# Seven block products in place of eight for gate and up pairs of the feed-forward parts of a two-layer hybrid decoder step

## Chip, cores and metric

The kernel runs on one core of a Trainium2 chip. The metric is the device time of one execution in microseconds, the median of the runs.

## What is computed

One inference step of a two-layer decoder, for a prompt of 512 tokens and 8 samples of one token, which share all weights. The 520 tokens are columns of one matrix of width 1024. Each layer is: half a feed-forward part (FFN), a mixer (layer 0: gated linear attention and gated DeltaNet; layer 1: stick-breaking attention and RG-LRU), half an FFN. So there are four FFNs:

```python
def half_ffn(x, g, w_gate, w_up, w_down):
    h = rmsnorm(x, g)
    return 0.5 * ((jax.nn.silu(h @ w_gate) * (h @ w_up)) @ w_down)
```

`w_gate` and `w_up` are 1024 x 2816, `w_down` 2816 x 1024, all fp32.

## The kernel before

It is written by engine, with semaphores placed by hand; each engine runs its list in order. All activations lie feature-major: `xT` is 8 tiles of 128 features x 520 tokens, and one matmul takes 260 of the tokens (HALF), so that a product of 520 columns fills two PSUM banks, a "pair"; there are four pairs. To keep fp32 accuracy every operand is split into a high part in the reduced format fp32r and the remaining low part, and each product is three: high x high, high x low, low x high.

The work of TensorE outside the mixers' inner parts is a list of **units** (`unit`, `step`, L2120 to L2138). A unit takes one 128-column tile of a weight matrix over 8 tiles of k (1024 rows): 8 x 3 x 2 = 48 matmuls. An FFN (`ffn_in`, `ffn_down`) is 44 units for gate and up, alternately, and 24 units for down (three k parts of 8, 8 and 6 tiles for each of the 8 output tiles): 3168 matmuls.

Around a unit the other engines do this:
- SP loads its 512 KB of weights into one of two places of `stage`, once the two splits that read that place are done (`unit_free`, L471).
- ScalarE writes the high part to one of four slots of `whi` (`split`, L765, L771), VectorE the low part (`split`, L1349, L1356), each three units ahead (`LOOKAHEAD`), when the unit that last used the slot is done.
- For a gate unit VectorE multiplies the result by `rstd`, the norm's factor, out of PSUM (`take`, L1393), and ScalarE applies SiLU (L813). For an up unit VectorE does the same multiplication, then the product of both (L1419); ScalarE writes its high part to `act_h` (L816), VectorE its low part (L1422).
- For a down tile VectorE adds half the result to `xT` (`update`, L1433); ScalarE squares it and writes the high part of the next stage's input `hh`, VectorE its low part `hl` and the sum of squares `ssum` (`square`, `add_square`).

What TensorE waits for in an FFN is `lo_ready` for the weights, and `gate_read` or `up_read` for the pair:

```python
if not peeled:
    pe.wait_ge(up_read if up else gate_read, n - 1)
...
unit(b + q, b + 4 * t + q, h_hi_tile, h_lo_tile, KD, pair(q), True, True,
```

## Time and profile before

| | |
|---|---|
| median of 3 runs | 2231.39 us (2229.24 to 2231.44) |
| the profiled execution: its time / its span | 2230.26 us / 2228.7 us |
| mean granted TensorE clock | 0.99 of full speed |
| busy: TensorE / VectorE / ScalarE | 2174.9 / 1067.8 / 769.9 us |
| HBM read / written | 188.52 / 8.05 MB |

The profile is of one execution of its own; all sums below are made in its microseconds from the start of the span. PE is TensorE, PEld its weight loads, DVE VectorE, ACT ScalarE, SP the queue of transfers, POOL GpSimd. Matmuls overlap, so the mean duration of one (283 ns) is longer than its share of a back-to-back stretch; the pitch is the length of such a stretch divided by its count.

### The profile page before, as it was taken

How to read it: one execution, taken by the hardware profiler on the slowest of the kernel's cores; microseconds unless marked ns; L12 is line 12 of the kernel's file. 1: busy time of each engine (PE TensorE's matmuls, PEld its weight loads, DVE VectorE, ACT ScalarE, POOL GpSimd, SP SyncE). 2: the span in 40 equal slices, each digit the busy share in tenths (PEclk: the TensorE clock that was granted, in tenths of full speed). 3: DMA queues.
4: the chain of work that ended last, by engine and by line, in shares of the span. 5: the costliest groups of instructions: out<-in, count | busy, mean ns of one | idle time of the engine just before them, and what ended most of it. 6: DMA issues, size and time to landing. Idle time of an engine off the chain costs nothing.

```text
span 2228.7 us, 41911 instructions
## 1 busy us (share of the span) xinstructions
PE 2174.9 (98%) x18340; PEld 2115.3 (95%) x18340; DVE 1067.8 (48%) x1536; ACT 769.9 (35%) x1060; POOL 66.8 (3%) x140
## 2 busy tenths in 40 slices
PE   7999999999988999999999999999999999999998
PEld 7999999998887899999999999999997599999997
DVE  5444433586555544444334444433568545444332
ACT  5222222344244442222223222222357633222222
POOL 0000000100110000000000000000102300000000
PEclk9999999999998999999999999999999999999999
DMA  4333333433200323333333333333324323333231
GB/s 135 99 87 94 93 90 86 115 89 82 77 7 2 100 87 94 94 87 93 95 88 95 89 92 96 91 88 98 100 67 143 125 76 104 87 95 95 88 92 59
DMA packets 355286, 199.15 MB, mean 89 GB/s; under 512 B 10070, under 2 KB 350194, under 8 KB 355096
## 3 DMA queue, kind: packets, MB, share of 16 engines
q1 hardware_dynamic: 346768, 174.49, 27.3%
q0 software_dynamic: 6160, 19.84, 3.1%
q8 instruction: 145, 2.38, 0.5%
q10 hardware_dynamic: 2176, 2.15, 0.3%
q14 instruction: 37, 0.30, 0.0%
HBM read 188.52 MB, written 8.05 MB: 88 GB/s over the span
## 4 chain that ended last, share of the span: by engine, by line
PE 93%; DVE 4%; ACT 2%; issue 1%; DMA 0%; ACTq 0%; DVEq 0%
PE PS L2136 84%; PE PS L2244 4%; PE PS L2784 1%; PE PS L2703 1%; PE PS L2717 0%; PE PS L2686 0%; DVE X L1681 0%; PE PS L2151 0%; PE PS L2769 0%; PE PS L2706 0%; PE PS L2589 0%; PE PS L2312 0%; DVE wlo L1356 0%; DMA prow_f<-in_ln_ffn 0%; DVE skX L1960 0%
## 5 line engine op out<-in xcount | busy, mean ns | idle before, releaser
L2136 PE MATMUL PS<-hh,whi 128*128 128x260 f32 x3600 | 729.4, 284 | 3.1 <-DVE hl L2059 1.8
L2136 PE MATMUL PS<-hh,wlo 128*128 128x260 f32 x3600 | 726.0, 283 | 0.0
L2136 PE MATMUL PS<-hl,whi 128*128 128x260 f32 x3600 | 725.0, 283 | 0.0
L1356 DVE TENSOR_TENSOR wlo<-stage,whi 128x1024 fp32r<-128x1024 f32 x337 | 412.3, 1223 | 471.2 <-ACT whi L771 467.6
L2136 PEld LDWEIGHTS PS<-hh,whi 128*128 128x128 f32 x3600 | 556.4, 189 | 6.0 <-DVE small L1495 1.5
L2136 PEld LDWEIGHTS PS<-hh,wlo 128*128 128x128 f32 x3600 | 555.6, 189 | 0.0
L2136 PEld LDWEIGHTS PS<-hl,whi 128*128 128x128 f32 x3600 | 554.2, 188 | 0.0
L771 ACT ACTIVATE whi<-stage 128x1024 fp32r<-128x1024 f32 x337 | 352.9, 1049 | 282.4 <-PE PS L2136 270.6
L2136 PE MATMUL PS<-act_h,whi 128*128 128x260 f32 x1408 | 284.0, 283 | 0.0
L2136 PE MATMUL PS<-act_h,wlo 128*128 128x260 f32 x1408 | 283.2, 282 | 0.0
L2136 PE MATMUL PS<-act_l,whi 128*128 128x260 f32 x1408 | 282.5, 282 | 0.0
L1393 DVE SCALAR_TENSOR_TENSOR tmp<-PS,rstd 128x520 f32<-128x520 f32 x176 | 123.1, 700 | 290.3 <-PE PS L2136 287.5
L2136 PEld LDWEIGHTS PS<-act_l,whi 128*128 128x128 f32 x1408 | 217.3, 188 | 0.0
L2136 PEld LDWEIGHTS PS<-act_h,whi 128*128 128x128 f32 x1408 | 216.8, 188 | 0.0
L2136 PEld LDWEIGHTS PS<-act_h,wlo 128*128 128x128 f32 x1408 | 216.7, 188 | 0.0
L816 ACT ACTIVATE act_h<-tmp 128x520 fp32r<-128x520 f32 x88 | 56.2, 638 | 412.8 <-DVE tmp L1419 412.8
L813 ACT ACTIVATE tmp<-tmp 128x520 f32<-128x520 f32 x88 | 56.4, 641 | 287.2 <-DVE tmp L1393 287.2
L783 ACT ACTIVATE tmp<-xT 128x520 f32<-128x520 f32 x48 | 30.7, 639 | 196.2 <-DVE xT L1433 196.2
L1422 DVE TENSOR_TENSOR act_l<-tmp,act_h 128x520 fp32r<-128x520 f32 x88 | 61.6, 700 | 62.1 <-ACT act_h L816 62.1
L1433 DVE SCALAR_TENSOR_TENSOR xT<-PS,xT 128x520 f32<-128x520 f32 x48 | 33.6, 700 | 96.8 <-PE PS L2136 96.8
L1419 DVE TENSOR_TENSOR tmp<-tmp 128x520 f32<-128x520 f32 x88 | 61.6, 700 | 3.0
L1372 DVE SCALAR_TENSOR_TENSOR hl<-xT,prm,hh 128x520 fp32r<-128x520 f32 x40 | 30.4, 760 | 53.1 <-ACT hh L785 53.1
(427 smaller groups left out, 1554.1 us busy)
## 6 DMA issues: line engine op xcount, KB each, us to landing
stage<-in_ffn_w_gate SPq DMA_DIRECT2D x88, 512.0 KB, 3.8
stage<-in_ffn_w_up SPq DMA_DIRECT2D x88, 512.0 KB, 3.8
stage<-in_ffn_w_down SPq DMA_DIRECT2D x64, 512.0 KB, 3.7
stage<-in_w_in_e SPq DMA_DIRECT2D x28, 512.0 KB, 3.8
stage<-in_ffn_w_down SPq DMA_DIRECT2D x32, 384.0 KB, 3.4
stage<-in_w_in_o SPq DMA_DIRECT2D x20, 512.0 KB, 3.7
stage<-in_w_out_e SPq DMA_DIRECT2D x8, 512.0 KB, 3.7
stage<-in_w_out_o SPq DMA_DIRECT2D x8, 512.0 KB, 3.7
```

Source lines behind the costliest of these rows:

```text
L771: act.activation(whi[:, s % SPLIT_SLOTS, :], stage[:, s % STAGE_SLOTS, :], ACT.Copy)\
L783: act.activation(tmp[:, slot, :], tile(xT, m), ACT.Square).then_inc(sq_ready, 1)
L813: act.activation(tmp[:, a, :], tmp[:, a, :], ACT.Silu).then_inc(gate_ready, 1)
L816: act.activation(act_h[:, bass.ds(2 * t + a, 1), :].rearrange("p a b -> p (a b)"), tmp[:, 2 + a, :], ACT.Copy).then_inc(act_hi, 1)
L1356: dve.tensor_tensor(wlo[:, slot, :], stage[:, s % STAGE_SLOTS, :], whi[:, slot, :].bitcast(F32), ALU.subtract).then_inc(lo_ready, 1)
L1372: dve.scalar_tensor_tensor(out=tile(hl, m), in0=tile(xT, m), scalar=prm[:, bass.ds(m + NORM_PRM[k], 1)], in1=tile(hh, m).bitcast(F32), op0 ...
L1393: return dve.scalar_tensor_tensor(out=dst, in0=psum, scalar=scale, in1=two(rstd[:]), op0=ALU.mult, op1=ALU.mult)
L1419: dve.tensor_tensor(tmp[:, 2 + a, :], tmp[:, a, :], tmp[:, 2 + a, :], ALU.mult)\
L1422: dve.tensor_tensor(tile(act_l, 2 * t + a), tmp[:, 2 + a, :], tile(act_h, 2 * t + a).bitcast(F32), ALU.subtract).then_inc(act_lo, 1)
L1433: dve.scalar_tensor_tensor(out=x, in0=psum, scalar=scale, in1=x, op0=ALU.mult, op1=ALU.add)\
L2136: mm = pe.matmul(psum[:, half, :], w, x(k)[:, half * HALF:(half + 1) * HALF], start=first and w is hi and x is rhs_hi, stop=last and w is lo)
L2244: return pe.matmul(out, w, x, start=True, stop=True)
```

## The change

In an FFN the gate and up units are taken in pairs of tiles, 2 x 128 columns, and 11 pairs follow each other. A pair's product is a 2 x 2 block matrix: output tile (first, second) by k tiles (even, odd) by token half. In place of the eight block products of a plain pair, `MODES` makes some of them a **group** ("S") of seven, after the Winograd form: gates of pairs 2 to 10, and ups of pairs 3, 5, 7, 9. Pairs 0 and 1 and the other ups stay units ("P"). A block product is 4 k tiles x 3 = 12 matmuls of 260 columns into one bank.

A group's 1 MB of weights is loaded into one half of a stage of twice the size (`stage`, `stage_x`). From it come four batches of split weights: `a` (the first tile as loaded; its k even and k odd halves serve P1 and P2), `b` (the second tile's odd half, P4), `c` and `d` (sums and differences, which VectorE makes in place in the stage, two behind `a`'s low part and two behind `b`'s; P5, P6 and P3, P7). Combinations of x, `ht_h` and `ht_l`, are made in pairs 0 and 1 (`head`): ScalarE writes `xb` and `ht_h`, VectorE four sums of 260 columns and `ht_l` for each of four tiles. The seven products are added up by VectorE (`add`): U2 = P1 + P6, C11 = P1 + P2, V = U2 + P5, C12 = V + P3, U3 = U2 + P7, C22 = U3 + P5, C21 = U3 + P4; ScalarE first copies P1 out of its bank. A group uses banks 0 to 3, and P3, P7 and P4 go to the banks of P6, P1 and P2; units of the same part use pairs 2 and 3. `rstd` is no longer applied to up results but to the down result.

The FFN has two chunks, pairs 0 to 5 and 6 to 10; behind each comes its share of the down product, each of 8 output tiles in two pieces. So every output tile is added to `xT` twice, now by two instructions (`update_down`). `plan_load` and `plan_batch` assign places and slots when the program is written (four slots of 8 k tiles, two of 4); `ahead(done, last)` makes all batches whose slot is free after event `done`, up to batch `last`, and `reach` waits for an event.

```diff
-LOOKAHEAD = 3
 SPLIT_SLOTS = 4
 STAGE_SLOTS = 2
 UNIT = 8
+
+CHUNKS = ((0, 6), (6, 11))
+MODES = ("PP", "PP") + ("SP", "SS") * 4 + ("SP",)
+HEAD = 2
+DOWN_PAIRS = (2, 3, 1, 0, 2, 1, 0, 3)
+DOWN_ORDER = [(0, 0), (1, 0), (0, 1), (1, 1)] + [(m, p) for m in range(2, 8) for p in range(2)]
+ORDER = ("P1", "P6", "P2", "P5", "P3", "P7", "P4")
+PRODUCTS = {"P1": ("a", 0), "P2": ("a", 1), "P3": ("d", 1), "P4": ("b", 0), "P5": ("c", 0), "P6": ("c", 1), "P7": ("d", 0)}
 LN_EXP = "natural_log_exp_and_others"
 
 
 
...
+def ffn_events(chunks=CHUNKS, modes=MODES):
+
+
+    events, group = [], 0
+    for c, (t0, t1) in enumerate(chunks):
+        for t in range(t0, t1):
+            for up in range(2):
+                if modes[t][up] == "S":
+                    events.extend(("prod", group, which, t, up) for which in ORDER)
+                    group += 1
+            for n in (2 * t, 2 * t + 1):
+                events.extend(("unit", n, up) for up in range(2) if modes[t][up] == "P")
+        events.extend(("piece", c, m, p) for m, p in DOWN_ORDER)
+    return events
 
 
...
+                    for kind, slots, first, last, tiles in (("a", range(4), "P1", "P2", 8), ("b", (4, 5), "P4", "P4", 4),
+                                                            ("c", range(4), "P6", "P5", 8), ("d", range(4), "P3", "P7", 8)):
+                        BY_FIRST[f, g, kind] = plan_batch(kind, load, slots, at[first] - 1, at[last], GROUPS * f + g, tiles)
...
+            for m, p in DOWN_ORDER:
+                done = event_done(f, ("piece", c, m, p))
+                k0, k1 = part_of(c, p)
+                load = plan_load(phase, ("piece", k0, k1, m), 1, False)
+                slots = (4, 5) if p else range(4)
+                BY_FIRST[done - 1] = plan_batch("unit", load, slots, done - 1, done, tiles=k1 - k0)
...
+                def group_step(g, which, t, up, done, late):
+
+                    own = BY_FIRST[f, g, "a"].n + (6 if MODES[t][1] == "P" else 4)
+                    q = GROUPS * f + g
+                    if which == "P1":
+                        if late:
+                            high(late.pop())
+                        reach(done)
+                        if q:
+                            act.wait_ge(block_sum, BLOCK_SUMS * (q - 1) + C11_SUM)
+                        act.activation(snapT[:, 2, :], PS[:, banks_of(q)["P1"], 0:HALF], ACT.Copy).then_inc(p1_copied, 1)
+                        ahead(done, own - 1)
+                    elif which == "P2":
+                        ahead(done, own)
+                    elif which == "P5":
+                        ahead(done, own + 1)
+                    elif which == "P3":
+                        ahead(done, own + 2)
+                        half_of(2 * t, up)
+                    elif which == "P7":
+                        ahead(done, own + 3)
+                    elif which == "P4" and up:
+                        late.append(2 * t + 1)
+                    elif which == "P4":
+                        silu(2 * t + 1)
...
+                if batch.kind in ("a", "b"):
+                    half = (stage if batch.load.quarter < 2 else stage_x)[:]
+                    k = half.rearrange("p s (k n) -> p (s k) n", n=2 * P)
+                    a11, a21 = k[:, 0::2, 0:P], k[:, 0::2, P:2 * P]
+                    a12, a22 = k[:, 1::2, 0:P], k[:, 1::2, P:2 * P]
+                    if batch.kind == "a":
+                        dve.wait_ge(lo_ready, batch.n + 1)
+                        sum_of(batch, 0, a11, a11, a21, ALU.subtract)
+                        sum_of(batch, 1, a21, a21, a22, ALU.add)
+                    else:
+                        dve.wait_ge(lo_ready, batch.n + 1)
+                        sum_of(batch, 2, a22, a22, a11, ALU.subtract)
+                        sum_of(batch, 3, a12, a12, a22, ALU.subtract)
+                made[0] += 1
...
+                def product(n, up_of):
+
+                    dve.wait_ge(gate_ready, base + n + 1)
+                    if up_of is None:
+                        up_of = two(tmp[:, 2 + n % 2, :])
+                    elif base + n >= 2:
+                        dve.wait_ge(act_lo, base + n - 1)
+                    dve.tensor_tensor(two(tmp[:, 2 + n % 2, :]), two(tmp[:, n % 2, :]), up_of, ALU.mult)\
+                       .then_inc(prod_ready, 1)
...
+                        product(n, pair(2 * (n % 2) + 1))
+                        dve.wait_ge(t_act, X_TURNED + 2 * (KP * f + n) + 2)
+                        dve.tensor_tensor(ht_l[:, :, n, :], snapT[:], ht_h[:, :, n, :].bitcast(F32), ALU.subtract)\
+                           .then_inc(t_dve, 1)
+                        low(n)
+                        if n == 1:
+                            zero_sum(s + 1)
...
+                def half_of(n, up, q):
+
+                    dve.wait_ge(block_sum, BLOCK_SUMS * q + (C21_SUM if n % 2 else C12_SUM))
+                    if up:
+                        product(n, None)
+                    else:
+                        dve.tensor_tensor(tmp[:, n % 2, :], tmp[:, n % 2, :], rstd[:], ALU.mult).then_inc(gate_read, 1)
+
+                def add(q, number, out, in0, in1, of_own=0):
+
+                    if of_own:
+                        dve.wait_ge(block_sum, BLOCK_SUMS * q + of_own)
+                    dve.tensor_tensor(out, in0, in1, ALU.add).then_inc(block_sum, 1)
+
+                def group_step(g, which, t, up, done, late):
+
+                    q = GROUPS * f + g
+                    own = BY_FIRST[f, g, "a"].n + (6 if MODES[t][1] == "P" else 4)
+                    bank = {w: PS[:, n, 0:HALF] for w, n in banks_of(q).items()}
+                    u2, u3, p1 = (snapT[:, n, :] for n in range(3))
+                    (c11, c12), (c21, c22) = ([tmp[:, a + 2 * up, h * HALF:(h + 1) * HALF] for h in range(2)] for a in range(2))
+                    if which == "P1":
+                        if late:
+                            low(late.pop())
+                        ahead(done, own - 1)
+                    elif which == "P2":
+                        reach(done)
+                        if q:
+                            dve.wait_ge(block_sum, BLOCK_SUMS * q)
+                        dve.wait_ge(p1_copied, q + 1)
+                        add(q, U2_SUM, u2, p1, bank["P6"])
+                        if base + 2 * t >= 2:
+                            dve.wait_ge(act_lo if up else prod_ready, base + 2 * t - 1)
+                        add(q, C11_SUM, c11, p1, bank["P2"])
+                        ahead(done, own)
+                    elif which == "P5":
+                        ahead(done, own + 1)
+                    elif which == "P3":
+                        reach(done)
+                        add(q, V_SUM, c12, u2, bank["P5"], U2_SUM)
+                        add(q, C12_SUM, c12, c12, bank["P3"], V_SUM)
+                        half_of(2 * t, up, q)
+                        ahead(done, own + 2)
+                        if up:
+                            low(2 * t)
+                    elif which == "P7":
+                        reach(done)
+                        add(q, U3_SUM, u3, u2, bank["P7"])
+                        dve.wait_ge(act_lo if up else prod_ready, base + 2 * t)
+                        add(q, C22_SUM, c22, u3, bank["P5"], U3_SUM)
+                        ahead(done, own + 3)
+                    elif which == "P4":
+                        reach(done)
+                        add(q, C21_SUM, c21, u3, bank["P4"])
+                        half_of(2 * t + 1, up, q)
+                        if up:
+                            late.append(2 * t + 1)
...
+            def update_down(s, f, c, m, done):
+
+                reach(done)
+                psum, y, x = pair(DOWN_PAIRS[m]), two(tmp[:, 2 + m % 2, :]), two(xT[:, m, :])
+                dve.scalar_tensor_tensor(out=y, in0=psum, scalar=0.5, in1=two(rstd[:]), op0=ALU.mult, op1=ALU.mult)\
+                   .then_inc(x_part, 1)
+                dve.wait_ge(x_part, 3 * KD * f + (2 * KD + m if c else 2 * m) + 1)
...
+            def block_product(batch, at, x_hi, x_lo, bank, alone):
+
+                hi, lo = (slot_w(batch.slot, low) for low in (False, True))
+                for j in range(KP):
+                    c = (j if alone else 2 * j + at) * P
+                    for n, (w, x) in enumerate(((hi, x_hi), (hi, x_lo), (lo, x_hi))):
+                        mm = pe.matmul(PS[:, bank, 0:HALF], w[:, c:c + P], x[:, j, :], start=j == 0 and n == 0,
+                                       stop=j == KP - 1 and n == 2)
+                mm.then_inc(unit_done, 1)
...
+                def group_product(g, which, t, up):
+
+                    q = GROUPS * f + g
+                    kind, at = PRODUCTS[which]
+                    batch = BY_FIRST[f, g, kind]
+                    if g == 0 and which == "P1":
+                        pe.wait_ge(t_dve, 5 * KP * (f + 1))
+                        pe.wait_ge(gate_read, base + 2 * HEAD - 1)
+                        pe.wait_ge(prod_ready, base + 2 * HEAD - 1)
+                    if t == CHUNKS[1][0] and not up and which == "P1":
+                        pe.wait_ge(x_part, part + 2 * 7)
+                    older = {"P1": C12_SUM, "P6": U3_SUM, "P2": C22_SUM, "P5": C21_SUM}
+                    newer = {"P3": U2_SUM, "P4": C11_SUM}
+                    if which == "P7":
+                        pe.wait_ge(p1_copied, q + 1)
+                    elif which in newer:
+                        pe.wait_ge(block_sum, BLOCK_SUMS * q + newer[which])
+                    elif q:
+                        pe.wait_ge(block_sum, BLOCK_SUMS * (q - 1) + older[which])
+                    pe.wait_ge(lo_ready, batch.n + 1)
+                    bank = banks_of(q)[which]
+                    buf = {"P1": (0, 0), "P2": (0, 1), "P3": (0, 2), "P4": (1, 3), "P5": (1, 0), "P6": (1, 1), "P7": (1, 2)}
+                    turned, of = buf[which]
+                    x_hi, x_lo = ((ht_h, ht_l) if turned else (hb_h, hb_l))
+                    block_product(batch, at, x_hi[:, of], x_lo[:, of], bank, kind == "b")
```

The rows below are of VectorE's list, each with what it waits for (`unit_done` counts units and products, `hi_ready` high parts, `block_sum` the sums U2 to C21). First the list before, in the middle of an FFN: five rows for a pair of units.

```order
L1393 SCALAR_TENSOR_TENSOR tmp<-PS,rstd 128x520 [waits act_lo,unit_done]
L1419 TENSOR_TENSOR tmp<-tmp 128x520 [waits gate_ready,up_read]
L1422 TENSOR_TENSOR act_l<-tmp,act_h 128x520 [waits act_hi]
L1356 TENSOR_TENSOR wlo<-stage,whi 128x1024 [waits unit_done,hi_ready]
L1393 SCALAR_TENSOR_TENSOR tmp<-PS,rstd 128x520 [waits prod_ready,unit_done]
```

Up result, product, low part of the activation, low part of a weight tile, gate result; another low part of a weight tile follows.

Now the change, the gate group of pair 3, the first pair with both parts grouped, from the end of its product P2 on (L1730 is a sum of products, L1604 a low part of weights, L1596 a sum of weights).

```order
L1730 TENSOR_TENSOR snapT<-snapT,PS 128x260 [waits p1_copied,block_sum,unit_done]
L1730 TENSOR_TENSOR tmp<-snapT,PS 128x260 [waits prod_ready]
L1604 TENSOR_TENSOR wlo<-stage,whi 128x1024 [waits unit_done,hi_ready]
L1596 TENSOR_TENSOR stage<-stage 128x4x128 [waits lo_ready]
L1596 TENSOR_TENSOR stage<-stage 128x4x128 [waits sums]
L1604 TENSOR_TENSOR w4l<-stage,w4h 128x512 [waits unit_done,hi_ready]
L1596 TENSOR_TENSOR stage<-stage 128x4x128 [waits sums,lo_ready]
L1596 TENSOR_TENSOR stage<-stage 128x4x128 [waits sums]
L1730 TENSOR_TENSOR tmp<-snapT,PS 128x260 [waits block_sum,unit_done]
L1730 TENSOR_TENSOR tmp<-tmp,PS 128x260 [waits block_sum]
L1724 TENSOR_TENSOR tmp<-tmp,rstd 128x520 [waits block_sum]
L1604 TENSOR_TENSOR wlo<-stage,whi 128x1024 [waits unit_done,hi_ready]
```

U2 and C11 come first; then, for the next group, batch a with two sums of weights and batch b with two; then V and C12 of this group, its first multiplication by `rstd`, and batch c of the next. U3, C22, batch d, C21 and a second multiplication follow.

The up group of the same pair runs the same list with products in place of the multiplications. Its last part, and the first rows of the next pair (gate group, plain ups), from C12 on:

```order
L1730 TENSOR_TENSOR tmp<-tmp,PS 128x260 [waits block_sum]
L1680 TENSOR_TENSOR tmp<-tmp 128x520 [waits gate_ready,block_sum]
L1604 TENSOR_TENSOR wlo<-stage_x,whi 128x1024 [waits unit_done,hi_ready]
L1670 TENSOR_TENSOR act_l<-tmp,act_h 128x520 [waits act_hi]
L1730 TENSOR_TENSOR snapT<-snapT,PS 128x260 [waits unit_done]
L1730 TENSOR_TENSOR tmp<-snapT,PS 128x260 [waits block_sum,act_lo]
L1604 TENSOR_TENSOR wlo<-stage_x,whi 128x1024 [waits unit_done,hi_ready]
L1730 TENSOR_TENSOR tmp<-snapT,PS 128x260 [waits unit_done]
L1680 TENSOR_TENSOR tmp<-tmp 128x520 [waits gate_ready,block_sum]
L1670 TENSOR_TENSOR act_l<-tmp,act_h 128x520 [waits act_hi]
L1604 TENSOR_TENSOR wlo<-stage,whi 128x1024 [waits unit_done,hi_ready]
L1730 TENSOR_TENSOR snapT<-snapT,PS 128x260 [waits p1_copied,block_sum,unit_done]
```

The last row is U2 of the next pair's gate group; ahead of it stand the low part of this pair's second activation tile and the low part of the first plain up tile's weights. From U2 to U2 this list has 17 rows for the gate group and 20 for the up group.

## Rows read from the trace of the kernel before

**Rows 1.** The page: busy time, share of span and instructions of each engine.
```profile
PE 2174.9 (98%) x18340; PEld 2115.3 (95%) x18340; DVE 1067.8 (48%) x1536; ACT 769.9 (35%) x1060; POOL 66.8 (3%) x140
```
**Rows 2.** Chain that ended last (start us, us, what): three FFNs.
```profile
34.25 380.47 PE PS L2136 x3168
...
807.29 380.46 PE PS L2136 x3168
...
1188.62 380.46 PE PS L2136 x3168
```
**Rows 3.** Busy by stretch: length, PE, PEld, DVE, ACT, POOL, clock, DMA share, GB/s.
```profile
1188.00:1569.00 381.00, 381.00 (x3172) 380.92 (x3171) 160.89 (x181) 109.79 (x133) 5.62 (x13) 1.00 0.32 93
```
**Rows 4.** Chain, 1705 to 1725 us: attention matmuls (x counts two for one).
```profile
1710.36 2.30 PE PS L2717 x8
1712.66 2.13 PE PS L2686 x6
```
**Rows 5.** Groups by line and shape: busy us, mean ns | idle before.
```profile
L1356 DVE TENSOR_TENSOR wlo<-stage,whi 128x1024 fp32r<-128x1024 f32 x337 | 412.3, 1223 | 471.2 <-ACT whi L771 467.6 <-issue 3.5
...
L1419 DVE TENSOR_TENSOR tmp<-tmp 128x520 f32<-128x520 f32 x88 | 61.6, 700 | 3.0
...
L1731 DVE TENSOR_TENSOR prE<-prE 128x512 f32<-128x512 f32 x4 | 2.8, 693 | 0.1
...
L1684 DVE TENSOR_TENSOR X<-X,PS 128x256 f32<-128x256 f32 x4 | 1.7, 422 | 1.1 <-PE PS L2244 1.0
...
L771 ACT ACTIVATE whi<-stage 128x1024 fp32r<-128x1024 f32 x337 | 352.9, 1049 | 282.4 <-PE PS L2136 270.6 <-DMA stage<-in_w_in_e 5.1 <-DMA stage<-in_w_in_o 3.5
L813 ACT ACTIVATE tmp<-tmp 128x520 f32<-128x520 f32 x88 | 56.4, 641 | 287.2 <-DVE tmp L1393 287.2
...
L1000 ACT ACTIVATE T<-PS 128x256 f32<-128x256 f32 x20 | 6.5, 375 | 2.8 <-PE PS L2244 2.7
```
**Rows 6.** Instructions of VectorE in order of time: start us, us, what.
```profile
1684.12 0.69 DVE L1393 SCALAR_TENSOR_TENSOR prO<-PS,rstd 128x520 f32<-128x520 f32 x1
1684.73 0.69 DVE L1926 TENSOR_TENSOR rgR<-rgA 128x520 f32<-128x520 f32 x1
1685.46 0.70 DVE L1927 SCALAR_TENSOR_TENSOR rgR<-rgR,rgT 128x520 f32<-128x520 f32 x1
```
**Rows 7.** Instructions of ScalarE in order of time, inside an FFN.
```profile
151.09 0.64 ACT L816 ACTIVATE act_h<-tmp 128x520 fp32r<-128x520 f32 x1 [4.91 <-DVE tmp L1419]
151.64 1.04 ACT L771 ACTIVATE whi<-stage 128x1024 fp32r<-128x1024 f32 x1
```
**Rows 8.** Instructions of TensorE around a wait for VectorE.
```profile
1609.90 0.41 PE L2136 MATMUL PS<-hh,wlo 128*128 128x260 f32 x2
1611.20 1.33 PE L2244 MATMUL PS<-prO,wrg 128*128 128x260 f32 x5 [0.88 <-DVE prO L1393]
```
**Rows 9.** The instruction of VectorE between them.
```profile
1610.35 0.70 DVE L1393 SCALAR_TENSOR_TENSOR prO<-PS,rstd 128x520 f32<-128x520 f32 x1 [3.38 <-PE PS L2136]
```
**Rows 10.** Chain, 27 to 34 us: sums of squares, each on the last.
```profile
28.26 0.71 DVE ssum L2095
...
29.07 0.71 DVE ssum L2095
```
**Rows 11.** The page: DMA issues of the gate weights, KB each, us to landing.
```profile
stage<-in_ffn_w_gate SPq DMA_DIRECT2D x88, 512.0 KB, 3.8
```
**Rows 12.** Busy by stretch, as rows 3, in the DeltaNet part.
```profile
680.00:700.00 20.00, 17.92 (x429) 16.51 (x426) 13.27 (x31) 9.64 (x32) 0.00 (x0) 1.00 0.01 3
700.00:720.00 20.00, 15.80 (x213) 14.42 (x209) 11.89 (x34) 6.46 (x22) 0.00 (x0) 0.75 0.00 1
```
**Rows 13.** TensorE's waits, 680 to 700 us: total us, times, longest.
```profile
PE PS L2244 <- DVE X L1681: 2.1, 2, 1.4
```
**Rows 14.** TensorE's waits, 700 to 720 us.
```profile
PE PS L2244 <- DVE cutB L1688: 3.4, 1, 3.4
```

More of the change, by code:

```diff
@@ L20 @@
 from contextlib import ExitStack
+from dataclasses import dataclass
 import concourse.bass as bass
@@ L531, in mix_e, with tiles4 @@
+            def tiles4(phase, skip, w, column, first, last):
+                for q in range(4 * first, 4 * last):
+                    fetch(LOADS[phase][skip + q], w[:, :, (q - 4 * first) * P + column:(q - 4 * first + 1) * P + column])
             def mix_e():
@@ L835, in _, with link @@
+            chain = [0]
+            def link(ins):
+                chain[0] += 1
+                ins.then_inc(act_chain, 1)
             chain = [0]
@@ L1363, in zero_sum, with ahead, reach @@
+            def ahead(done, last=None):
+                while made[0] < len(BATCHES) and BATCHES[made[0]].free <= done and (last is None or made[0] <= last):
+                    make()
+            def reach(done):
+                assert all(batch.first >= done for batch in BATCHES[made[0]:made[0] + 16])
+                dve.wait_ge(unit_done, done)
             def zero_sum(k):
```

662 lines of the change are left out of this document (412 added, 250 removed).

## The prediction

> **What bounds the kernel now.** I read the engine totals first, then the chain that ended last, then one feed-forward stage (FFN), then the single instructions. TensorE is busy for 98% of the span, VectorE for 48%, ScalarE for 35% [rows 1]. In the chain the three FFNs that stand whole in it are one piece each, 3168 matmuls in 380.46 us [rows 2]: TensorE waits for nothing there, and a matmul of 260 columns costs 380.46 / 3168 = 0.1201 us. Over the same stretch VectorE is busy 160.89 of 381 us and ScalarE 109.79, at a granted clock of 1.00 [rows 3]. So removed matmuls shorten the path one for one, as long as nobody makes TensorE wait. The times below are set against the profiled execution (2230.26 us); the median of the runs shown is 1.1 us above it. A measurement can tell a change from none at about 0.2%, 4.5 us.
>
> **What goes.** A pair of tiles as plain units is 2 x 48 = 96 matmuls; as a group it is 7 products of 12, 84. Each FFN has 13 groups (nine gate, four up), so 4 x 13 x 12 = 624 matmuls go: 624 x 0.1201 = **-74.9 us**. A product lasts 12 x 0.1201 = 1.441 us, a group 10.09, a unit 5.765. I call a tile pair with only its gates grouped SP (180 matmuls, 21.6 us) and one with both grouped SS (168, 20.2 us).
>
> Does a matmul of a product cost the same? A product adds into one bank, while a unit alternates between two. The nearest rows are the attention's: L2717 adds 1280 columns into one bank in 2.30 us, L2686 puts 1152 columns into three banks in 2.13 us [rows 4], 1.80 against 1.85 ns a column. I take no difference; 2% either way on 4368 such matmuls would be 10 us.
>
> **What VectorE gets.** Durations from rows of the same shape [rows 5]: low half of a weight tile 1.22 us (L1356); 520 columns 0.70 (L1419); 512 columns, for the sums of weights and the half-size low part, 0.69 (L1731); 256 columns with one operand in PSUM, for the sums of products, 0.42 (L1684). A gate group is 7 product sums, 3 low halves and a half-size one, 4 weight sums and 2 multiplications by rstd: 2.94 + 3.66 + 0.69 + 2.76 + 1.40 = 11.45 us, against 10.09 on TensorE. An SP pair adds 2 low halves and 4 instructions of 520 columns: 16.7 us against 21.6. An SS pair is 2 x 11.45 + 1.40 = 24.3 against 20.2. Over SP and SS together TensorE still has the longer sum (41.8 against 41.0), so the totals do not decide; the order does.
>
> **The order.** VectorE takes its instructions in order, and in each group the low halves and sums of the *next* group stand between the sums that free this group's banks. P3 waits for the sum U2, the next P1 for C12, the next P6 for U3, the next P2 for C22. I follow VectorE from the end of P2 in the gate group of an SS pair, where it has just been waiting, to the U2 of the next SP group, for which that group's P3 waits: 38 instructions, namely 15 product sums, 7 low halves, 2 half-size ones, 8 weight sums, 6 of 520 columns: 6.30 + 8.54 + 1.38 + 5.52 + 4.20 = 25.9 us.
>
> To this come the steps between rows. An instruction that needs nothing new starts 0.08 us before the end of its predecessor's row (1684.12 + 0.69, next at 1684.73), one that needs its predecessor's result 0.04 after it (1684.73 + 0.69, next at 1685.46) [rows 6]. By the waits in the order 17 are of the first kind and 16 of the second: -1.4 + 0.6. VectorE then waits four times for ScalarE, whose 520 columns take 0.64, a whole high half 1.05, 256 columns from PSUM 0.375 [rows 5], a next one starting 0.55 after a start [rows 7]. Before the second U2: the SiLU that follows the last rstd multiplication stands ahead of the copy of P1, 0.04 + 0.55 + 0.38 + 0.04 = 1.0. Before the next low half: 0.2. At the next SP group: the late high part of the activation, 0.7, and behind it the copy of P1 and the unit's high half, 0.55. Together 2.45. From TensorE to VectorE: the last two matmuls start at 1609.90, so a next would at 1610.14, and VectorE starts at 1610.35 [rows 8, 9], 0.21; back, 1611.05 to 1611.20, 0.15.
>
> Sum: 25.9 - 1.4 + 0.6 + 2.45 + 0.36 = 27.9. In the same stretch TensorE has 15 products (P5, P3, P7, P4, a whole group, P1, P6, P2, P5), 21.6 us. It stands **6.3 us** in each SS-to-SP passage; I expect it as waits of about 0.8 each before the up group's P1 and P6, then 1.5, 1.4 and 1.8 before P1, P6 and P3 of the SP group. In the SP pair VectorE catches up (two units, 11.5 us, with four instructions to do) and the next SS starts clean. An FFN has three such passages (the SS pairs 3, 7 and 9): 12 x 6.3 = **+75.6**.
>
> Both ends of this price: with every follower 0.08 early and ScalarE always in time it is 25.9 - 2.6 + 0.36 - 21.6 = 2.1 us (+25 in all); with every follower 0.10 late, as in the chain of ssum (0.71 long, one each 0.80) [rows 10], it is 25.9 + 3.3 + 2.45 + 0.36 - 21.6 = 10.4 (+125). I take 6.3, since the neighbours in an FFN are those of [rows 6], two or three Vector instructions in a row.
>
> Here a rule bears on the sum. The Trainium skill, VectorE: DVE Perf Modes, section The DRAIN you can't avoid, says that a semaphore between chained Vector instructions costs nothing extra. The trace differs, 0.12 us for each dependence [rows 6]; by the rule the 16 dependent ones would gain 1.9 us a passage and the whole would come out 23 us lower.
>
> Other waits that are added:
> - The SS pair before the down product of the first chunk (pair 5): the first two of these waits alone. Up to C12 it is 0.21 + 1.68 + 1.22 + 0.69 + 2.76 - 0.12 + 0.15 = 6.6 against 4 products, 5.8; from there to U3 0.70 + 1.22 + 0.42 - 0.12 = 2.2 against P1, 1.44. Together 1.6; 4 x 1.6 = **+6.4**. Ends: 0, with all followers early, and 3.
> - The first group waits for the last `ht_l` (1040 columns, 1.24 by L1356's row plus 16 elements), which VectorE does after the product of the unit that has just ended: 0.21 + 0.62 + 1.24 + 0.15 = 2.2; 4 x 2.2 = **+8.9**. Below: 0, if it were done before that unit's end; nothing in the order allows it.
> - After the last down product, two instructions of 520 columns in place of one: **+0.7**; in the other three FFNs the next stage's first unit covers it (5.0 us for its first seven k steps, against some 3.9 for the chain of five instructions that the eighth waits for).
>
> At nothing: the combinations of x in the head (VectorE some 10 us at the fullest of the four tiles, under 11.5 of two units; beyond that the excess is paid); the second update of the down product (3.4 us under 8.65 a tile in the first chunk, 4.6 under 7.2 in the second); ScalarE (5.4 us a group under 10.09); SP's loads. A group's 1 MB goes as one transfer after the half buffer is free. 512 KB land in 3.8 us [rows 11]; at twice that, 7.6 us, it is still earlier than needed, except in the SP group after an SS pair, where up to 5 us of delay falls under its two units. If that cover failed, each of the twelve passages would pay the excess over it.
>
> Sum: 2230.3 - 74.9 + 75.6 + 6.4 + 8.9 + 0.7 = 2247.0; with the 1.1 us to the median, **2248**.
>
> **Rivals.**
> - *The order costs only the difference of the sums.* An SS pair has 24.3 - 0.8 = 23.5 us on VectorE against 20.2: 3.3 us each passage, if ScalarE's waits and the SP group's first low half are hidden. 12 x 3.3 = 40; 2231.4 - 74.9 + 40 + 16 = 2212, faster. For it: VectorE idles 2.2 us early in the SS pair. Against: it idles there because it waits for P2, and cannot take later work forward. The point from which it decides is (74.9 - 16) / 12 = 4.9 us a passage: below that the change wins. 0.2.
> - *The totals decide after all*: VectorE's lag is always absorbed by a neighbouring SP pair, as 41.0 against 41.8 would allow. 2231.4 - 74.9 + 9.6 = 2166. Against it: each P1 waits for the group just before. 0.12.
> - *Waiting on several semaphores costs more.* 20 of the 38 rows name two or three; at 0.10 each 2 us a passage, 2272. The chain of ssum [rows 10] speaks for it, [rows 6] against. 0.12.
> - *A dependence between Vector instructions costs nothing* (16 x 0.12 less): 2225. Against it: the 0.04 after a predecessor's end in [rows 6]. 0.04. (The Trainium skill's rule above would give this.)
> - *The matmul's pitch changes in products*, so that the 624 fewer matmuls are not 74.9 us: 2238 to 2258. 0.02.
>
> A fall of the granted clock I leave out: from 680 to 700 us TensorE waits twice, up to 1.4 us, at 1.00 (2.4 GHz); it fell to 0.75, between the two levels, from 700 to 720, which holds a wait of 3.4 us [rows 12 to 14]. I expect none so long.
>
> **Numbers.** Forecast 0.50: 2248, and by itself 2233 to 2265. For 8 in 10 I leave out the second rival and half of the third: 2203 to 2268. Faster by over 0.2%: 0.2 + 0.12 + most of 0.04 = 0.34; within 0.2%: the forecast's lower edge, 0.10; slower: 0.56.
>
> **What the profile after should show.** 18340 - 624 = 17716 matmuls; FFN pitch 0.1201; in each FFN's SS-to-SP passage five waits of TensorE for VectorE's product sums, 6.3 us together, and one of 2.2 us before the first group; VectorE some 70% busy. If TensorE's waits there are under 4.9 us a passage I am wrong on the side; if they come before other products, or on weights, in the mechanism.

## The result and the profile after

The change is slower: 2263.66 us median of four runs (2261.82 to 2266.73) against 2231.41 (2229.24 to 2233.72), a ratio of 1.0146 with a 95% interval of 1.0128 to 1.0163. Forecast: 2248, range 2203 to 2268. The profiled execution of after took 2265.16 us (span 2263.5, mean clock 0.983), 34.9 more than that of before.

The page's busy times, against [rows 1], and below them TensorE's waits for VectorE inside the FFNs (total us, times, longest):

```profile
PE 2127.6 (94%) x17716; PEld 2052.0 (91%) x17716; DVE 1462.5 (65%) x2332; ACT 889.1 (39%) x1280; POOL 67.5 (3%) x140
```
```profile
PE PS L2520 <- DVE snapT L1730: 40.8, 40, 1.6
PE PS L2520 <- DVE tmp L1730: 23.8, 28, 1.3
PE PS L2520 <- DVE ht_l L1712: 10.1, 4, 4.3
...
PE PS L2499 <- DVE hb_l L1640: 6.9, 3, 2.8
```

17716 matmuls, as forecast; VectorE is busy for 65% of the span, where some 70% was forecast; and TensorE is busy for 47 us less. But it waits: L2520 is a block product, L1730 a sum of products on VectorE, L1712 makes `ht_l`, L1640 the last part of h at the end of an FFN. A whole FFN, to be read against [rows 3] (same columns):

```profile
819.00:1207.00 388.00, 367.97 (x3010) 363.52 (x3009) 260.11 (x381) 140.09 (x189) 0.00 (x0) 1.00 0.31 92
```

TensorE has 20 us of idle time in it where it had none; VectorE is busy 260 us instead of 161. One passage from an SS to an SP pair, on TensorE's instructions in order of time (first us, duration; in brackets the idle time before it and who ended it):

```profile
895.87 0.39 PE L2520 MATMUL PS<-hb_h,whi 128*128 128x260 f32 x1 [0.53 <-DVE tmp L1730]
898.07 0.39 PE L2520 MATMUL PS<-ht_h,whi 128*128 128x260 f32 x1 [0.50 <-DVE snapT L1730]
...
908.27 0.39 PE L2520 MATMUL PS<-hb_h,whi 128*128 128x260 f32 x1 [1.29 <-DVE tmp L1730]
911.08 0.39 PE L2520 MATMUL PS<-ht_h,whi 128*128 128x260 f32 x1 [1.11 <-DVE snapT L1730]
917.30 0.39 PE L2520 MATMUL PS<-hb_h,whi 128*128 128x260 f32 x1 [1.64 <-DVE snapT L1730]
```

These are the five forecast waits, before P1 and P6 of the up group and P1, P6 and P3 of the SP group's gates. The brackets leave out the modelled tail of the last matmul: from start to start, less the pitch, they are 0.69, 0.66, 1.46, 1.27 and 1.79, and the second matmul behind each is another 0.1 late. Together **6.4 us**, where the forecast had 6.3. Over the kernel 28 + 40 such waits hold 23.8 + 40.8 us in brackets; with 68 x 0.26 that is 82.3, against 75.6 + 6.4 = 82.0. On VectorE the stretch from the first U2 to the second:

```profile
889.62 0.42 DVE L1730 TENSOR_TENSOR snapT<-snapT,PS 128x260 f32<-128x260 f32 x1 [2.21 <-PE PS L2520]
...
901.83 0.43 DVE L1730 TENSOR_TENSOR snapT<-snapT,PS 128x260 f32<-128x260 f32 x1 [1.08 <-ACT snapT L1038]
...
914.47 0.70 DVE L1670 TENSOR_TENSOR act_l<-tmp,act_h 128x520 fp32r<-128x520 f32 x1 [0.70 <-ACT act_h L1008]
915.69 1.23 DVE L1604 TENSOR_TENSOR wlo<-stage,whi 128x1024 fp32r<-128x1024 f32 x1 [0.52 <-PE PS L2520]
916.83 0.42 DVE L1730 TENSOR_TENSOR snapT<-snapT,PS 128x260 f32<-128x260 f32 x1
```

889.62 to 917.25 is 27.6 us, where the working gave 25.9 - 1.4 + 0.6 + 2.45 = 27.55; VectorE idles in it for 1.08 + 0.70 + 0.52 = 2.3: the first two for ScalarE; the third, which the working gave to ScalarE's high half, the profile puts down to TensorE (both end at about 915.7).

So the miss of some 16 us is not there. It lies in two places.

**Behind the head.** TensorE's wait for the last `ht_l` in FFN1, forecast at 2.2, is 1.94 in its bracket. But the matmuls behind it start 0.22 us apart instead of 0.12. By stretch (columns as in [rows 3], the clock third from the end):

```profile
70.00:78.00 8.00, 6.80 (x35) 6.80 (x36) 2.98 (x3) 1.97 (x3) 0.00 (x0) 0.57 0.43 133
...
862.00:868.00 6.00, 6.00 (x38) 6.00 (x39) 1.67 (x2) 1.33 (x2) 0.00 (x0) 0.72 0.40 143
866.00:872.00 6.00, 6.00 (x52) 6.00 (x51) 4.56 (x6) 2.73 (x4) 0.00 (x0) 1.00 0.09 12
```

From 862 to 868 us, in FFN1, the granted clock is at its lower level (1.2 of 2.4 GHz) for some 3.5 us; TensorE has no gap, and 38 matmuls stand where the next stretch has 52: 14 x 0.12 = 1.7 us. In FFN0 (70 to 78 us) the wait is 4.3 us and the half-speed piece longer: 6.80 / 0.12 = 57 matmuls would have fitted, 35 are there, 2.6 us.

**At the turn to the next stage.** TensorE's first unit of the next stage, then the two engines that make the last part of h for it:

```profile
1206.97 0.50 PE L2499 MATMUL PS<-hb_h,whi 128*128 128x260 f32 x2 [1.98 <-DVE hb_l L1640]
```
```profile
1194.05 1.06 ACT L960 ACTIVATE whi<-stage 128x1024 fp32r<-128x1024 f32 x1 [4.50 <-DMA stage<-in_ffn_w_up]
1196.00 1.06 ACT L960 ACTIVATE whi<-stage 128x1024 fp32r<-128x1024 f32 x1 [0.89 <-DMA stage<-in_ffn_w_gate]
```
```profile
1197.09 1.23 DVE L1604 TENSOR_TENSOR wlo<-stage,whi 128x1024 fp32r<-128x1024 f32 x1 [0.72 <-ACT whi L960]
1198.24 0.69 DVE L1807 SCALAR_TENSOR_TENSOR tmp<-PS,rstd 128x520 f32<-128x520 f32 x1
...
1202.28 1.22 DVE L1604 TENSOR_TENSOR wlo<-stage,whi 128x1024 fp32r<-128x1024 f32 x1
1203.41 0.69 DVE L1807 SCALAR_TENSOR_TENSOR tmp<-PS,rstd 128x520 f32<-128x520 f32 x1
...
1206.16 0.76 DVE L1640 SCALAR_TENSOR_TENSOR hb_l<-xT,prm,hb_h 128x520 fp32r<-128x520 f32 x1 [1.32 <-ACT hb_h L980]
```

The last down product ended by 1199.7 (the next stage's first matmul starts at 1199.72), but VectorE takes it up (L1807) at 1203.41: the column before it was late, because both engines' lists put the next stage's weight splits ahead of the update, and those waited for their loads.

### The profile page after: what moved, and what is told of

It reads as the page before. It is cut to its first block and busy times, and to the rows that moved or that the text cites. A ratio compares the mean times of both kernels' runs of the same rounds, so it can differ in the third digit from the quotient of the medians.

```text
span 2263.5 us, 42306 instructions
## 1 busy us (share of the span) xinstructions
PE 2127.6 (94%) x17716; PEld 2052.0 (91%) x17716; DVE 1462.5 (65%) x2332; ACT 889.1 (39%) x1280; POOL 67.5 (3%) x140
## 5 line engine op out<-in xcount | busy, mean ns | idle before, releaser
L2499 PE MATMUL PS<-hb_h,whi 128*128 128x260 f32 x1936 | 396.3, 286 | 8.7 <-DVE hb_l L1640 6.9
L2499 PE MATMUL PS<-hb_h,wlo 128*128 128x260 f32 x1936 | 392.6, 285 | 0.0
L2499 PE MATMUL PS<-hb_l,whi 128*128 128x260 f32 x1936 | 391.0, 283 | 0.0
L2499 PEld LDWEIGHTS PS<-hb_h,whi 128*128 128x128 f32 x1936 | 302.1, 190 | 12.6 <-DVE hb_l L1640 7.6
L1604 DVE TENSOR_TENSOR wlo<-stage,whi 128x1024 fp32r<-128x1024 f32 (+1 forms) x209 | 251.5, 1203 | 94.6 <-ACT whi L960 84.8
L2499 PEld LDWEIGHTS PS<-hb_h,wlo 128*128 128x128 f32 x1936 | 300.0, 190 | 0.0
L2499 PEld LDWEIGHTS PS<-hb_l,whi 128*128 128x128 f32 x1936 | 299.1, 189 | 0.0
L960 ACT ACTIVATE whi<-stage 128x1024 fp32r<-128x1024 f32 (+1 forms) x209 | 215.1, 1037 | 173.2 <-DVE stage L1596 91.5
L2520 PE MATMUL PS<-hb_h,whi 128*128 128x260 f32 x624 | 183.5, 294 | 53.5 <-DVE tmp L1730 23.8
L1604 DVE TENSOR_TENSOR wlo<-stage_x,whi 128x1024 fp32r<-128x1024 f32 (+1 forms) x148 | 174.8, 1186 | 50.5 <-ACT whi L960 48.7
L2520 PE MATMUL PS<-ht_h,whi 128*128 128x260 f32 x624 | 180.5, 289 | 21.2 <-DVE snapT L1730 21.2
L2520 PE MATMUL PS<-hb_l,whi 128*128 128x260 f32 x624 | 178.6, 286 | 0.0
L2520 PE MATMUL PS<-hb_h,wlo 128*128 128x260 f32 x624 | 178.4, 286 | 0.0
L2520 PE MATMUL PS<-ht_l,whi 128*128 128x260 f32 x624 | 177.5, 284 | 0.0
L2520 PE MATMUL PS<-ht_h,wlo 128*128 128x260 f32 x624 | 177.3, 284 | 0.0
L1807 DVE SCALAR_TENSOR_TENSOR tmp<-PS,rstd 128x520 f32<-128x520 f32 x64 | 44.7, 698 | 204.0 <-PE PS L2499 204.0
L2520 PEld LDWEIGHTS PS<-hb_h,whi 128*128 128x128 f32 x624 | 119.4, 191 | 62.8 <-DVE tmp L1730 29.5
```

What stands on the lines that cost most here:

```text
L960: act.activation(split_out(batch, False), staged(batch), ACT.Copy).then_inc(hi_ready, 1)
L1604: dve.tensor_tensor(split_out(batch, True), staged(batch), split_out(batch, False).bitcast(F32), ALU.subtract).then_inc(lo_ready, 1)
L1807: dve.scalar_tensor_tensor(out=y, in0=psum, scalar=0.5, in1=two(rstd[:]), op0=ALU.mult, op1=ALU.mult)\
L2499: mm = pe.matmul(psum[:, half, :], w, x(k, half), start=first and w is hi and x is rhs_hi, stop=last and w is lo)
L2520: mm = pe.matmul(PS[:, bank, 0:HALF], w[:, c:c + P], x[:, j, :], start=j == 0 and n == 0, stop=j == KP - 1 and n == 2)
```

## The experiments

**Only gate groups.** Edit:

```
-MODES = ("PP", "PP") + ("SP", "SS") * 4 + ("SP",)
+MODES = ("PP", "PP") + ("SP",) * 9
```

> Nine gate groups per feed-forward part and no up group, so no SS pair. Theory (VectorE's ordered list is longer than TensorE's work in an SS pair, and TensorE pays for it in the passage to the SP pair): twelve passages of 6.3 us and the four waits of 1.6 us before the down pieces go (-82 us), and 4 x 4 lost groups bring back 4 x 4 x 12 matmuls at 0.1201 us (+23.1 us): 2205 us, with no wait of over 0.3 us between the head and the down pieces of a chunk. Rival (each group costs TensorE something by itself, through its banks or its semaphores): only 4 of 13 groups' share of about 25 us per part goes, -31 + 23: 2256 us.

Measured: 2202.61 us (2201.49 to 2203.89), 0.9875 of before (0.9859 to 0.9892). It took 61.1 us off, where the theory said 58.9. Of TensorE's waits for VectorE in the FFNs three kinds are left, in the head and at the turns:

```profile
PE PS L2520 <- DVE ht_l L1712: 10.1, 4, 4.3
...
PE PS L2499 <- DVE hb_l L1640: 6.0, 3, 2.1
...
PE PS L2499 <- DVE xT L1810: 1.9, 2, 1.4
```

The third is new: 1.4 and 0.4 us before the first unit that follows FFN1 and FFN2. Between the head and the turn the nine groups of an FFN cost TensorE no wait; the four up groups cost more than three times what they save (61.1 + 23.1 = 84.2 us against 23.1).

**No sums of weight blocks.** `make()` on VectorE no longer calls `sum_of`, and ScalarE doesn't wait for it:

```
-                if batch.kind == "c":
-                    act.wait_ge(sums, 4 * batch.group + 3)
-                if batch.kind == "d":
-                    act.wait_ge(sums, 4 * batch.group + 4)
...
-                if batch.kind in ("a", "b"):
+                if False:
```

> The four sums of weight blocks of each group are left out, with ScalarE's waits for them; the products are then made from the plain blocks, and the output isn't the reference's. All matmuls, block sums and buffers stay. Theory (VectorE's list): 2.8 us less on VectorE per group, 5.6 per SS pair against a lag that costs 6.3 per passage, so most of the waits inside the chunks go: 2180 to 2195 us, with FFN0's wait before its first group shorter by about 2 us. Rival (latency of the block sums' semaphores, or the banks, set the waits): they stay where they are, 2260 us or more.

Measured: 2196.31 us (2193.66 to 2200.81), 0.9853 of before (0.9837 to 0.9870): 67 us off with the same matmuls, buffers and block sums, and 1 us above the expected range. The waits that are left:

```profile
PE PS L2516 <- DVE snapT L1726: 16.7, 12, 1.5
...
PE PS L2516 <- DVE ht_l L1708: 7.8, 4, 1.9
```

One wait per passage (1.4) in place of five, so it is the length of VectorE's list that TensorE waits for; neither banks nor semaphores by themselves. The second row explains FFN0's long head wait: it fell from 4.3 to 1.9. In the change VectorE makes the sums of the first group in the middle of the head, and from the first gate result to the last product it needs the same time in FFN0 and FFN1 (35.02 to 69.31 us and 825.78 to 859.99). But TensorE ends its units of the head 31.7 us after that first result in FFN0 and 34.0 us after it in FFN1, so in FFN0 VectorE is 2.4 us late for the last product. Rows of the change, FFN0 first:

```profile
59.65 1.42 DVE L1596 TENSOR_TENSOR stage_x<-stage_x 128x512 f32<-128x512 f32 x2
...
69.31 0.69 DVE L1680 TENSOR_TENSOR tmp<-tmp,PS 128x520 f32<-128x520 f32 x1
...
859.99 0.70 DVE L1680 TENSOR_TENSOR tmp<-tmp,PS 128x520 f32<-128x520 f32 x1 [0.34 <-PE PS L2499]
```

The last product of the head is taken up without any idle time in FFN0, but in FFN1 VectorE stands waiting for it.

**The head in another order.** ScalarE makes `xb` before the SiLU, VectorE `ht_l` before the product:

```
-                        silu(n)
...
                         act.activation(xb[:], xT[:, 2 * n, :], ACT.Copy, scale=h_scale(s, 2 * n)).then_inc(t_act, 1)
+                        silu(n)
...
                     ahead(done - 1)
+                    if up:
+                        dve.wait_ge(t_act, X_TURNED + 2 * (KP * f + n) + 2)
+                        dve.tensor_tensor(ht_l[:, :, n, :], snapT[:], ht_h[:, :, n, :].bitcast(F32), ALU.subtract)\
+                           .then_inc(t_dve, 1)
                     reach(done)
```

> In the head, ScalarE makes xb ahead of the silu, and VectorE makes ht_l ahead of the product. Theory: the wait for the last ht_l (2.1 us in three parts, 4.4 in FFN0) goes, -10.7 us; and if the granted clock falls because of that wait, the half-speed matmuls behind it go too (1.7 us in three parts, some 2.8 in FFN0), -18 us in all: 2245 us with the clock at 1.00 in the first groups. Rival (the clock falls for another reason, at the change from 520-wide units to 260-wide groups): 2253 us, and the matmuls of the first P1 still run at half the clock.

Measured: 2251.23 us (2250.59 to 2255.28), 1.0092 of before (1.0075 to 1.0108): 12.4 off. In three FFNs the wait is gone, in FFN0 2.4 us of it stay. The wait, and the stretches that answer to those of the change:

```profile
PE PS L2521 <- DVE ht_l L1688: 2.4, 1, 2.4
```
```profile
70.00:78.00 8.00, 7.29 (x48) 7.29 (x49) 3.95 (x6) 3.03 (x4) 0.00 (x0) 0.79 0.44 133
...
862.00:868.00 6.00, 6.00 (x52) 6.00 (x51) 3.98 (x6) 3.94 (x6) 0.00 (x0) 1.00 0.27 96
```

Where the wait is gone the clock stays at 1.00 with 52 matmuls for 38; where 2.4 us are left it still falls. So the fall goes with the wait, not with the change from 520-wide units to products. The time alone lies nearer the rival's 2253; the rows decide. The expected 18 us counted FFN0's wait as gone too; 3 x (2.1 + 1.7), and in FFN0 1.9 of the wait and 1.1 of the lower clock, make 14.4, 2 us more than was measured.

**Update first at the turn.** For the last two columns of the second chunk:

```
+                        if c and p and m >= 6:
+                            update_down(s, f, c, m, done)
+                            add_square(s + 1, m, m % 2)
                         ahead(done - 1)
-                        if p:
+                        if p and not (c and m >= 6):
```

and the same on ScalarE with `square`.

> At the last two columns of the second chunk's down pieces, VectorE's update and ScalarE's square stand ahead of the next weights' splits. Theory (the two engines' lists put the splits, and the loads they wait for, in front of the update): the 2.0, 2.8 and 2.2 us before the last part of h at the turn of FFN1, FFN0 and FFN2 shrink to 0.5 or so, and some 0.5 each before them: 2255 us. Rival (the chain from the last product to hb_l is that long by itself, or the late weights then hold TensorE instead): 2262 us or more.

Measured: 2254.55 us (2253.56 to 2258.05), 1.0113 of before (1.0096 to 1.0129): 9.1 off. The turn of FFN1 now:

```profile
1203.31 0.51 PE L2504 MATMUL PS<-hb_h,whi 128*128 128x260 f32 x2 [0.32 <-DVE hb_l L1642]
```

0.32 where it was 1.98; over the three turns 6.9 us became 0.9. The other 3 us are the clock again: behind the two longer of these waits (2.8 and 2.2 us, at the turns of FFN0 and FFN2) the change has 0.72, and this run 1.00 (stretches of the change first, then of this run):

```profile
417.00:423.00 6.00, 5.28 (x31) 5.28 (x32) 1.33 (x3) 1.18 (x1) 2.98 (x9) 0.72 0.99 262
1596.00:1602.00 6.00, 5.81 (x32) 5.44 (x33) 0.76 (x3) 3.04 (x4) 0.00 (x0) 0.72 0.10 25
```
```profile
413.00:419.00 6.00, 5.73 (x48) 5.53 (x48) 3.59 (x6) 3.49 (x4) 5.73 (x16) 1.00 0.85 239
1588.00:1594.00 6.00, 5.67 (x44) 5.35 (x43) 2.95 (x5) 5.45 (x7) 3.18 (x5) 1.00 0.60 163
```

**Two of the four weight sums on GpSimd.** The two `sum_of` behind the split of b leave VectorE's list; GpSimd gets a loop over these batches:

```
+            pool.wait_ge(lo_ready, batch.n + 1)
+            pool.wait_ge(sums, 4 * batch.group + 2)
+            pool.tensor_tensor(a22, a22, a11, ALU.subtract).then_inc(sums, 1)
+            pool.wait_ge(sums, 4 * batch.group + 3)
+            pool.tensor_tensor(a12, a12, a22, ALU.subtract).then_inc(sums, 1)
```

> All thirteen groups stay; two of the four sums of weight blocks of each group (those behind the split of b) move from VectorE to GpSimd. Theory (length of VectorE's list): leaving out all four sums took 67 us off, so taking 1.42 of the 2.84 us per group from VectorE takes off about half, 25 to 45 us: 2220 to 2239 us, if GpSimd takes no longer than about 1.5 us for one sum of 128x512 (estimate: its row of 128x512 selects has 0.69 us). Rival (GpSimd is much slower, or slows VectorE while both work, so that the splits of c and d come late): 2264 us or more, with TensorE waiting for the weights of P6 or P3 in place of the block sums.

Measured: 2265.60 us (2263.31 to 2270.22), 1.0167 of before (1.0148 to 1.0185), no gain over the change. The sums by line, then VectorE beside one of them:

```profile
L943 POOL TENSOR_TENSOR stage_x<-stage_x 128x512 f32<-128x512 f32 x36 | 59.6, 1655 | 2.8
L941 POOL TENSOR_TENSOR stage_x<-stage_x 128x512 f32<-128x512 f32 x36 | 46.5, 1290 | 1023.3 <-DVE w4l L1619 1023.3
```
```profile
908.30 1.10 DVE L1691 TENSOR_TENSOR tmp<-tmp 128x520 f32<-128x520 f32 x1
910.01 1.61 DVE L1619 TENSOR_TENSOR wlo<-stage_x,whi 128x1024 fp32r<-128x1024 f32 x1 [0.62 <-ACT whi L975]
```
```profile
912.62 0.39 PE L2531 MATMUL PS<-ht_h,whi 128*128 128x260 f32 x1 [2.60 <-DVE snapT L1741]
```

A sum takes 1.3 and 1.65 us on GpSimd for 0.7 on VectorE, so the high part that needs it comes later (VectorE stands 0.62 for it); and VectorE's own instructions beside it take 1.10 and 1.61 in place of 0.70 and 1.22, so 0.8 of the 1.42 saved are lost here; over the kernel VectorE is busy only 33 us less (1462.5 to 1429.2), where 104 sums of 0.69, 72 us, left its list. In this passage P1 of the SP group waits no longer (1.29 before), but P6 waits 2.60 for 1.11. In all, TensorE's waits for sums of products fell from 68 to 35 and from 82.3 to 73.6 us, tails included; but behind five of the twelve waits of 2.6 us the granted clock fell (last section), which cost some 7.5 us by the starts of the matmuls there. The rival has the time and both its reasons; its sign, waits of TensorE for weights, isn't there: all 35 are for sums of products.

**Three edits together**: gate groups only, the head's and the turn's order.

> Nine gate groups per part, ht_l and xb early in the head, update first at the turn, all three in one. Theory (three separate losses, so their gains add up): 2202.6 - 12.4 - 9.1 = 2181 us, faster than both kernels. Rival (the removed waits shift to each other): 2190 us or more.

Measured: **2178.29 us** (2177.02 to 2178.38), 0.9772 of before (0.9756 to 0.9788): the gains add up to within 3 us, and the version beats before by 2.3%. FFN1 as a stretch:

```profile
796.00:1163.00 367.00, 366.74 (x3058) 366.54 (x3057) 233.23 (x329) 133.35 (x177) 0.00 (x0) 1.00 0.32 96
```

367.0 / 3058 = 0.1200 us per matmul, as before, with 756 of them in products: the pitch is the same there. And 36 groups at 1.44 us are 51.9 us, of which the version shows 51.3.

**The change's thirteen groups, with GpSimd and both orders.**

> Thirteen groups, two of the four weight sums on GpSimd, ht_l and xb early in the head, update first at the turn. Theory: the time of the run with the sums on GpSimd less 12.4 and 9.1 us: 2199 to 2218 us; it beats the nine-group combination (2181 us) only if GpSimd's share takes nearly all the waits of the passages away, which leaving out all four sums did not. Rival (GpSimd holds up the splits): 2240 us or more.

Measured: 2240.68 us (2238.80 to 2245.32), 1.0055 of before (1.0037 to 1.0073). The theory's 2199 to 2218 counted on a gain by GpSimd that did not come; the time is the rival's. Its subtraction holds: 2265.6 - 12.4 - 9.1 = 2244, so the two orders bring much the same here, and GpSimd's share brings nothing.

**SS pairs last in their chunks.** The three edits, with pairs 5 and 10 as SS:

```
+MODES = ("PP", "PP") + ("SP",) * 3 + ("SS",) + ("SP",) * 4 + ("SS",)
```

> As the nine-group combination, but the last pair of each chunk (pairs 5 and 10) is SS, so that no SS pair stands ahead of an SP pair: eleven groups per part. Theory (an SS pair costs TensorE nothing inside itself, and its bill is paid only by a group that follows it; ahead of down pieces it was 1.6 us): 2178.3 - 8 x (5.76 - 1.6) = 2145 us, faster than every kernel so far, with one wait of about 1.5 us before each row of down pieces. Rival (each SS pair costs its 6.3 us wherever it stands): 2178.3 + 8 x 0.5 = 2183 us.

Measured: 2181.59 us (2181.51 to 2183.94), 0.9784 of before (0.9768 to 0.9800). As recorded, the theory's 2145 missed by 37 us, and the rival's 2183 lies close. But the numbers of the expectation have a slip: 5.76 is what four groups save; one saves 12 x 0.12 = 1.44. With it the theory says 2178.3 + 8 x (1.6 - 1.44) = 2179.6, the rival 2178.3 + 8 x (6.3 - 1.44) = 2217. The run stands with the theory, and so do TensorE's rows, two short waits in the up group of the SS pair itself and none of the three others:

```profile
916.60 0.39 PE L2526 MATMUL PS<-hb_h,whi 128*128 128x260 f32 x1 [0.53 <-DVE tmp L1733]
918.81 0.39 PE L2526 MATMUL PS<-ht_h,whi 128*128 128x260 f32 x1 [0.50 <-DVE snapT L1733]
```

But it also shows that an up group gains nothing even in its best place: 1.44 saved, some 1.6 paid inside the pair itself. (That is 1.3 us in all; the run is 3.3 us above the one without SS pairs.)

**Two SS pairs last in their chunks**, pairs 4, 5, 9 and 10, thirteen groups as in the change:

> As the run before it, but the last two pairs of each chunk are SS: thirteen groups per part, as in the change itself, only in other places. Theory: the first of two SS pairs now has a group behind it and hands on its lag, 4 us of VectorE's list over TensorE's 20.2 us and the five waits of a passage; the second SS pair adds its own. Per chunk that gives 5.76 back and takes 6.3: 2145 + 8 x 0.5 = 2149 us, between 2140 and 2160. Rival (a second SS pair behind the first costs much more, since no SP pair lets VectorE catch up): 2165 us or more. Rival (the down pieces absorb it): 2145 - 46 + 13 = 2112 us.

Measured: 2213.91 us (2212.86 to 2214.84), 0.9929 of before (0.9912 to 0.9945). All three recorded numbers carry the same slip: the time is far from the theory's 2149 and from the 2112 of "the down pieces absorb it", and on the side of the rival "much more" (2165 or more). With the slip mended the theory says 2179.6 + 8 x (6.3 - 1.44) = 2218.5, "the down pieces absorb it" 2168, and "much more" would lie above 2218.5. The run stands with the theory, somewhat below it. The second SS pair of a chunk has these waits, after two of 0.5 in the first:

```profile
912.52 0.39 PE L2526 MATMUL PS<-hb_h,whi 128*128 128x260 f32 x1 [1.29 <-DVE tmp L1733]
915.33 0.39 PE L2526 MATMUL PS<-ht_h,whi 128*128 128x260 f32 x1 [1.11 <-DVE snapT L1733]
925.58 0.39 PE L2526 MATMUL PS<-hb_h,whi 128*128 128x260 f32 x1 [1.20 <-DVE tmp L1733]
927.78 0.39 PE L2526 MATMUL PS<-ht_h,whi 128*128 128x260 f32 x1 [0.49 <-DVE snapT L1733]
```

The lag is handed to whatever group follows. The wait before P3, 1.64 in an SP pair, isn't there, and by these rows the second pair adds some 5.1 us where 6.3 was reckoned. (The chunks' last SS pairs in the run before had 0.53 and 0.50 alone.)

## Why the prediction came out as it did

Its terms, with what after and the runs show for each in the profiled execution:

| term | forecast | found | from |
|---|---|---|---|
| 624 matmuls fewer | -74.9 | -74.9 | x17716; pitch 0.1200 in the run of three edits |
| twelve passages and pair 5 | +82.0 | +82.3 | the 68 waits |
| head, last `ht_l` | +8.9 | +10.8 | 2.1 in three FFNs, 4.46 in FFN0 |
| lower clock behind the head | 0 | +7.7 | 3 x 1.7 + 2.6 |
| turns of the first three FFNs | 0 | +9.1 | run with the update first |
| after the last down product | +0.7 | +0.7 | 3.09 before the norm for 2.36 |
| sum | +16.7 | +35.7 | profiled execution: +34.9 |

The agreement is good to some 2 us and no closer: TensorE reached the product of the first norm at 31.22 us in after and at 33.13 in before, 1.9 us that no term holds, and the turns' 9.1 is a difference of medians.

- **The side and the mechanism held.** "The totals do not decide; the order does": VectorE's list runs 27.6 us from one U2 to the other, against 21.6 of products. Taking the weight sums out of that list (67 us off), taking the SS pairs away (61 us off) and moving them (the last two runs) all say the same.
- **The price of a step held.** 0.08 early without and 0.04 late with a dependence were taken from three rows [rows 6]; VectorE's stretch came out within 0.1 us and the passage too (6.4 for 6.3). The bounds (2.1 and 10.4) were far wider than needed, but no row of before excluded them. The rule of the Trainium skill, VectorE: DVE Perf Modes, section The DRAIN you can't avoid, would have put the passage at 4.4; the five waits show 6.4, so the trace of after disagrees with it here as that of before did.
- **The rivals fell.** "The order costs only the difference of the sums" wanted 3.3 us a passage, "the totals decide after all" none, several semaphores 2 us more; the rows have 6.4. The pitch in products is the same, 0.1200.
- **The step that failed first: "in the other three FFNs the next stage's first unit covers it (5.0 us ... against some 3.9)".** The chain was sized well: in the change it takes 3.56 us from its first instruction to TensorE's next matmul (1203.41 to 1206.97), 3.8 with the step from TensorE to VectorE. What the working left out is where the chain *starts*. In the change VectorE and ScalarE had three weight splits of the next stage ahead of it in their lists, two of them waiting for loads, and it started 3.7 us late (1203.41 for 1199.7); in the run with the update first it starts 1.9 us late, and TensorE waits 0.32. The lists in order would have shown the splits; the cover was compared with the chain alone.
- **The second: "A fall of the granted clock I leave out ... I expect none so long".** The waits were forecast at 2.2 and less, and the trace of before had 1.4 without and 3.4 with a fall [rows 12 to 14]. 2.2 lay between, so the term had two ends, 0 and about 2 us for each such wait, and should have had a place in the range. A look beyond those 40 us would have said more: the trace of before also holds a wait of 1.97 us that ends at 613.29 us, with the lower clock behind it (TensorE's waits, then a stretch, clock 0.50):

```profile
PE PS L2244 <- DVE cutB L1583: 2.0, 1, 2.0
```
```profile
615.00:621.00 6.00, 6.00 (x30) 5.90 (x31) 1.41 (x7) 2.37 (x10) 1.37 (x3) 0.50 0.18 46
```

- **The third, small: the head's wait is 2.2 in every FFN.** In FFN0 VectorE is 2.4 us late, and the first group's weight sums keep it from catching up; the run without them has 1.9 there.

The time came out near the upper edge of the forecast's own range (2265), but not for that edge's reason: the steps of VectorE were priced right, and the two terms set to zero carried it there.

## What to carry to other kernels

When a change removes work from the busiest engine by giving the next one more, compare their sums not over the whole but over the stretch between two points where one waits for the other, and walk the second engine's list in order through it; the walk was right to 0.1 us here. Apply the same walk to each place that is called covered: ask when the covering chain starts, not only how long it is. And look at each part of such a change by itself: nine of the thirteen groups bring their 1.44 us each almost in full once the head and the turn are in order, and the other four lose more than all that.
